# A hybrid decoder layer: when one load queue fetches attention rows and cached values beside gate weights, and when GpSimd may start on the next sample

### Which function is being tuned?

```
z = h @ w_in                          # columns: pool 512 | q,k,v x 3 groups | gate_pool 1024 | gate_attn 1024
o_g, lse_g = attention(q_g, k_g, v_g) # three head groups; for the samples over cached keys and values
attn   = sum_g softmax_g(lse)_g * o_g
merged = sigmoid(gate_pool) * (pool @ w_branch_pool) + sigmoid(gate_attn) * (attn @ w_branch_attn)
mix    = merged @ w_out
```

### What does the change do?

In the SyncE program `load_values` and `load_rows` become one function, `load_rows`: the three `vt` loads, then the wait for `c_done` and the load of `ct`. In the loop it stands ahead of `load_gated`, so the two weight loads are issued after the load of `ct`. In the GpSimd program the wait for `c_done` ahead of sample b is gone. The high and low part of the last sample (b = 7) are made after the eight turns, behind the last exponential and the last `combine`, where they stood ahead of both.

```diff
-            def load_values(n):
+            def load_rows(n):
                 for g in range(NG):
                     sp.wait_ge(s_pv, n * NG + (g + 1))
                     sp.dma_start(vt[g][:, 0, :] if g == 0 else vt[g][:, :, :], cached(1, g, n)).then_inc(sv_in[g], 16)
-
-            def load_rows(n):
-
                 sp.wait_ge(c_done, n + 1)
                 sp.dma_start(ct[:, :, :], os_[:, bass.ds(n * P, P), :].rearrange("g p c -> p g c")).then_inc(ct_in, 16)
...
-            load_values(0)
             load_rows(0)
             with sp.Fori(1, KC - 1) as j:
-                load_values(j)
+                load_rows(j)
                 load_gated(j + (GATE // P + 1))
-                load_rows(j)
-            load_values(KC - 1)
             load_rows(KC - 1)
...
                 pool.wait_ge(sv_in[0], 16 * (b + 1))
-                if b >= 1:
-                    pool.wait_ge(c_done, b + 1)
                 if b >= 2:
                     pool.wait_ge(s_lo, LO0 + b - 1)
...
                 split_tw(nxt[0], 1, nxt[1])
-                if last:
-                    high_sample(j)
...
             for j in range(KC):
                 gate(j, j == KC - 1)
+            high_sample(NB - 1)
...
             for j in range(KC):
                 gated(j, j == KC - 1)
-                if j == KC - 1:
-                    low_sample(j)
                 combine(j)
+            low_sample(NB - 1)
```

### What did one profiled run look like?

The page is one execution under the profiler, slowest core; times in us unless marked ns, Lnnn a source line. Parts: engine busy times, 40 slices in busy tenths (PEclk is TensorE's granted clock), DMA queues, the critical chain, the costliest instruction groups (busy, mean ns, idle before and its releaser), DMA issues.

```text
span 1528.2 us, 25416 instructions
## 1 busy us (share of the span) xinstructions
PE 1482.0 (97%) x9528; PEld 1371.9 (90%) x9528; DVE 942.5 (62%) x1550; ACT 591.5 (39%) x1092; POOL 395.1 (26%) x335
## 2 busy tenths in 40 slices
PE   7999999999999989999979999999999999999997
PEld 7889999999999989988859999999999997888875
DVE  6565465556666652155577777777777775464644
ACT  7234232233333341134354444544445444353432
POOL 1124234241466620000053332333323320000000
PEclk9999999999999999999999999999999999999999
DMA  7233455451254341322116665666652248665572
GB/s 265 61 111 129 130 173 186 148 177 37 83 159 127 117 122 37 116 83 97 59 39 215 209 215 177 208 222 219 201 175 73 79 130 314 209 223 177 155 240 66
DMA packets 145783, 227.74 MB, mean 149 GB/s; under 512 B 14003, under 2 KB 116401, under 8 KB 144799
## 3 DMA queue, kind: packets, MB, share of 16 engines
q1 hardware_dynamic: 136679, 203.97, 41.9%
q0 software_dynamic: 8736, 22.08, 3.9%
q10 hardware_dynamic: 288, 0.59, 0.1%
HBM read 196.46 MB, written 74.34 MB: 177 GB/s over the span
## 4 chain that ended last, share of the span: by engine, by line
PE 88%; DVE 5%; DMA 2%; ACT 2%; issue 2%; POOL 1%; SPq 0%; ACTq 0%; DVEq 0%; POOLq 0%
PE PS L1360 28%; PE PS L1186 16%; PE PS L1426 13%; PE PS L1081 9%; PE PS L1319 6%; PE PS L1062 4%; PE PS L1138 2%; PE PS L1110 1%; PE PS L1421 1%; PE PS L1124 1%; PE PS L1289 1%; PE PS L1043 1%; DMA as_stage<-acts 1%; PE PS L1094 1%; DMA tw_stage<-in_w_in 1%
## 5 line engine op out<-in xcount | busy, mean ns | idle before, releaser
L1360 PE MATMUL PS<-h_lo,wr_hi 128*128 128x264 f32 x1056 | 216.7, 286 | 0.0
L1360 PEld LDWEIGHTS PS<-h_lo,wr_hi 128*128 128x128 f32 x1056 | 165.1, 190 | 0.0
L1360 PE MATMUL PS<-t_hi,wr_hi 128*128 128x264 f32 x704 | 149.8, 292 | 7.1 <-DVE h_lo L2357 4.7
L2395 DVE TENSOR_TENSOR wd_lo<-wd_stage,wd_hi 128x1024 fp32r<-128x1024 f32 x66 | 80.8, 1224 | 118.8 <-ACT as_hi L1809 118.5
L1360 PE MATMUL PS<-h_hi,wr_hi 128*128 128x264 f32 x704 | 145.6, 288 | 0.7 <-DVE cext L2423 0.5
L1360 PE MATMUL PS<-t_hi,wr_lo 128*128 128x264 f32 x704 | 145.5, 286 | 0.0
L1808 ACT ACTIVATE wd_hi<-wd_stage 128x1024 fp32r<-128x1024 f32 x66 | 69.8, 1058 | 131.5 <-PE PS L1426 76.6
L1360 PEld LDWEIGHTS PS<-t_hi,wr_hi 128*128 128x128 f32 x704 | 110.7, 191 | 8.3 <-DVE h_lo L2357 5.1
L1360 PEld LDWEIGHTS PS<-h_hi,wr_hi 128*128 128x128 f32 x704 | 108.8, 189 | 3.6 <-issue 0.9
L2067 DVE TENSOR_TENSOR tw_lo<-tw_stage,tw_hi 128x1024 fp32r<-128x1024 f32 (+1 forms) x28 | 55.6, 1985 | 90.2 <-ACT tw_hi L1570 90.1
L1360 PEld LDWEIGHTS PS<-t_hi,wr_lo 128*128 128x128 f32 x704 | 110.6, 190 | 0.0
(11 more groups left out here) (319 smaller groups left out, 3569.7 us busy)
## 6 DMA issues: line engine op xcount, KB each, us to landing
wd_stage<-in_ffn_w_down SPq DMA_DIRECT2D x66, 512.0 KB, 3.6
tw_stage<-in_ffn_w_up SPq DMA_DIRECT2D x88, 256.0 KB, 4.9
out_k_s<-in_cache_k_w SPq DMA_DIRECT2D x8, 2044.0 KB
out_v_s<-in_cache_v_w SPq DMA_DIRECT2D x8, 2044.0 KB
qb<-zs SPq DMA_DIRECT2D x24, 512.0 KB, 5.2
acts<-cact POOLq DMA_DIRECT2D x22, 528.0 KB, 9.6
tw_stage<-in_w_in SPq DMA_DIRECT2D x20, 512.0 KB, 5.0
as_stage<-acts SPq DMA_DIRECT2D x44, 192.0 KB, 3.9
```

Of the source, the lines that this page charges most:

```text
L1360: last = pe.matmul(PS[:, bank + b, 0:BH], w[slot][:, k, :], x[:, k, b * BH:(b + 1) * BH], start=(k == 0 and j == 0), stop=(k == HK - 1 and ...
L2395: dve.tensor_tensor(wd_lo[slot][:, :], wd_stage[slot][:, :], wd_hi[slot][:, :].bitcast(F32), ALU.subtract)
```

### What were the times without the change?

| | |
|---|---|
| median of 3 runs | 1527.57 us (1527.17 to 1529.84) |
| the profiled execution | 1529.84 us, its span 1528.2 us |
| PE busy | 1482.0 us, 97% of the span |
| DVE, ACT, POOL busy | 942.5, 591.5, 395.1 us |
| mean granted TensorE clock | 0.99 |
| the stage of the change, 403.6 to 546.62 us | PE busy 136.9 of 143.0 us |
| the same stage | DVE busy 92.1, ACT 50.2, POOL 100.7 us |

### Faster or slower?

Run time went up by 3.1%.

| | before | after |
|---|---|---|
| median | 1528.7 us (4 runs, 1527.17 to 1529.85) | 1576.01 us (4 runs, 1573.27 to 1576.94) |
| the profiled execution | 1529.84, span 1528.2 | 1576.12, span 1574.5 |
| PE busy | 97% of the span | 95% |
| mean granted TensorE clock | 0.99 | 0.977 |

The ratio is 1.0307, with a 95% interval of 1.0289 to 1.0325: 47 us slower. The forecast was 1580.2, with a range of 1549 to 1598.

A forecast was written before the change was run, and what follows sets the result against it. TensorE was taken to bound the kernel. Turn 1 at 12.4, five turns at 34.4 and turn 7 to 8 at 5.8 sum to 52.6 us, added to the median 1527.57 for 1580.2; range 1549 to 1598.

The forecast's parts named there:

- The move of the weights: Weight loads behind c_done and ct: 3.3 us lost in turn 1, nothing in ordinary turns, whose slack is exactly used up.
- Sample 1 right behind sample 0: Turn 1: GpSimd starts sample 1 at about 419.65, combine(0) ends near 432.0, P(2) starts 12.4 us late.
- The loop that closes: P(2) to P(7): weights, low_sample, GpSimd's block, combine, next weights take 25.6 us a turn against TensorE's 18.40; 34.4 in all.
- The last turn: P(7) to P(8): 29.8 us against 23.98, so 5.8 longer.
- The last sample behind combine(7): Last sample's parts after the eight turns: no cost, covered by P(8)'s own matmuls; without cover at most 1.24 us.
- That the clock's cost hides in the wait: P(2) to P(7): TensorE's clock falls behind its waits, but the 1.6 us this costs lies inside the wait.
- the sign that I named: TensorE idle 5 to 8 us ahead of each of P(2) to P(7), released by the sigmoid.
- The other signs on the waits: Slot 0 split released by the weight load, c_done ending SyncE's longest wait, GpSimd's first operation right behind low_sample, every turn.
- Only turn 1 late: Rival: the loop doesn't bite in ordinary turns, as VectorE keeps the port between short operations; 1538 us, chance 0.12.
- nothing to be measured: Rival: no block in combine(0) either; 3.3 lost in turn 1 less 2.1 in the last, 1528.8 us, chance 0.07.
- Faster: Rival: GpSimd is out of turn 7 and TensorE's stall there goes; -3.2 us, 1524.4, chance 0.05.
- The loads share the engines: Rival: later loads slow the weights to 6.2 us, each of seven turns 1.25 longer; 1589 us, chance 0.06.

The follow-up runs named there:

- the fills: The kernel after, with GpSimd's products and sums replaced by fills of the same tiles, same waits, samples' part from caches left out: 1529.94 us, ratio 1.0009.

### Why was the prediction right, and where its sizes were off?

*The move of the weights costs 3.3 in turn 1 and just uses up the slack elsewhere.* 3.2 in turn 1 and 0.16 in each ordinary turn of the kernel with the order alone. The slack itself was read too large: turn 3's weights landed 5.91 us behind their issue in the kernel before, and not some 5, which left 2.9 us in hand and not 3.8. Moved behind `ct` they landed after 4.5, and so the sum held all the same. What I didn't foresee is that this kernel's last turn is 1.6 shorter.

*Sample 1 right behind sample 0, and combine(0) dragged along.* combine(0) ended at 431.07, where 432.0 was forecast (the stage began 0.95 earlier than before, so the two agree). P(2) late by 11.96, forecast 12.4. Two sizes within it cancel: counted from the stage's start GpSimd's block of sample 1 ended 0.9 us sooner than forecast, and what was left of `combine` behind it took 1.86 us and not 1. (The first two operations of `combine` on 4 numbers are maxima and not additions, which changes nothing in the sum.)

*The loop that closes, 25.6 us a turn.* The mechanism was right and the turn was 24.74: this is the term that was mis-sized, 34.4 for 30.1. Its parts, from turn 2 of the profile after:

| | forecast | measured |
|---|---|---|
| end of combine to the issue of the weights | 0.8 | 455.55 to 456.42: 0.87 |
| issue to landing | 4.95 | to ScalarE's split at 460.99: 4.57 |
| landing to GpSimd's start | 6.4 | to 466.85: 5.86 |
| GpSimd's block | 10.9 | to 477.76: 10.91 |
| what is left of combine | 2.6 | to 480.16: 2.40 |

GpSimd doesn't wait for slot 1's low part, whose 0.69 I had put in the row ahead of its block, but starts beside it, behind `low_sample` alone. And the weights landed sooner, not later, though six loads now leave within 4 us. The five terms come to 24.61.

*The last turn.* 5.83 for 5.8, which is nearer than its terms were. combine(6) ended 19.16 us behind its landing and not 19.9, while the next weights landed 5.78 behind their issue (579.71 to ScalarE's split at 585.49) and not 4.80: that the two nearly cancel is luck. The sum is 11.96 + 30.1 + 5.83 = 47.9 for 52.6, and less the 0.95 and 0.65 on either side of the stage it is the 46.3 by which the span grew.

*The last sample behind combine(7), at nothing.* Nothing to be told from no change by itself, and after the change its low part ends at 598.76, 1.2 us before its sum starts.

*That the clock's cost hides in the wait.* P(j) follows the loop whether the clock is at 0.92 or 0.88: 24.59 and 24.52 in the two turns shown. TensorE's idle time ahead of P(3) is 4.06 and not some 7: the turn is shorter by 0.9, and TensorE's longer busy time (20.5 where it was 18.4) fills the rest of the wait. Ahead of P(3) to P(7) it idles 3.1 to 5.4 us, so the sign that I named, 5 to 8 us in each turn, was met only ahead of P(6); ahead of P(2) it was 12.28. The other signs on the waits came as named; the turns lie at 24.5 to 25.25 us and so mostly under the 25 to 26.

The rivals. *Only turn 1 late* and *nothing to be measured* fell with the turns of 24.7. *Faster* fell with them. *The loads share the engines* fell for turns 1 to 5, in which the first weight load landed after 4.4 to 4.6 us; in turn 6 it was 5.20, and in the last turn the first of two took 5.76. The Trainium skill (DMA: Bandwidth & Descriptors, Issuing engines are not separate DMA queues), which I had set beside that rival, says that transfers run on the same engines and interleave. In these turns the first load wasn't lengthened by those issued behind it. What stands ahead of it did matter: in the kernel with only GpSimd free the three `vt` are issued right ahead of the weights in turns 2 to 6, and there the same load took 6.0 to 7.8 us.

What the fills showed is also what the Trainium skill says (SBUF — State Buffer, Who interferes with whom): a VectorE instruction with two SBUF inputs contends with a GpSimd instruction that reads SBUF and not with one that only writes. The runs agree: the same small operation takes 1.8 us beside products (`cmx` of combine(1) in the chain above) and 0.16 beside fills.

### What carries over to other kernels?

Before a load is moved behind a wait, ask what ends that wait and whether its own input hangs on the load: here each of two edits cost little alone, 7 and 1 us, and together they closed a loop through SyncE's queue, ScalarE, VectorE and GpSimd that set the pace from P(2) on. A wait that holds one engine back without any data behind it may be what keeps that engine's reads away from another's chain of small dependent operations, of which here four in a turn paid 1.8 to 2.0 us each. Put the loads that the busiest engine needs first in the queue, ahead of the waits for slower company.

### What did the runs show of the hardware?

A copy of 128x256 from SBUF to SBUF, at 0.29 us, has one input and yet was held up beside GpSimd's fills (0.53 to 0.99), which left the small operations with two SBUF inputs alone. The Trainium skill (SBUF — State Buffer, Who interferes with whom) has copies among the operations that can, under conditions, take both of VectorE's port pairs and so contend with GpSimd. The trace agrees with that for this copy.

Three independent products in a row, each with two SBUF inputs, took 4.92 us beside GpSimd's products and 1.09 to 1.10 without: here operations that don't depend on each other were held up as the dependent ones were.
